# The first tap of each causal convolution, with its bias, moves from VectorE to ScalarE

**Profile.** The page is one execution under the profiler, slowest core; times in us unless marked ns, Lnnn a source line. Parts: engine busy times, 40 slices in busy tenths (PEclk is TensorE's granted clock), DMA queues, the critical chain, the costliest instruction groups (busy, mean ns, idle before and its releaser), DMA issues.

```text
span 1660.7 us, 21594 instructions
## 1 busy us (share of the span) xinstructions
PE 1578.0 (95%) x8022; PEld 1329.3 (80%) x8022; DVE 1036.5 (62%) x1313; ACT 856.5 (52%) x1004; POOL 74.1 (4%) x38
## 2 busy tenths in 40 slices
PE   5999999999999999999999999999999799889987
PEld 5888888788778887988888788778888688668876
DVE  5978875555664544778885655564553665666664
ACT  4556666454354444556666554354443555554463
POOL 0011111000000000011111000000000010001000
PEclk9999999999999999999999999999999899989999
DMA  6444444344455464444444434445545452436251
GB/s 225 153 153 149 136 150 167 134 152 152 151 189 194 158 206 150 178 152 152 140 141 170 147 139 152 152 162 210 193 166 221 171 181 102 156 123 231 101 186 47
DMA packets 40114, 265.47 MB, mean 160 GB/s; under 512 B 4407, under 2 KB 5592, under 8 KB 9560
## 3 DMA queue, kind: packets, MB, share of 16 engines
q1 hardware_dynamic: 37816, 259.89, 43.8%
q10 hardware_dynamic: 2208, 4.35, 0.7%
HBM read 262.39 MB, written 1.84 MB: 159 GB/s over the span
## 4 chain that ended last, share of the span: by engine, by line
PE 78%; DVE 8%; issue 6%; ACT 6%; DMA 1%; ACTq 0%; DVEq 0%; SPq 0%
PE ps L563 21%; PE ps L565 20%; PE ps L564 20%; PE ps L568 4%; ACT w_high L1067 3%; PE ps L841 2%; DVE scratch L1461 2%; PE ps L842 2%; PE ps L843 2%; DVE w_low L1461 2%; PE ps L695 2%; DVE conv L1554 1%; ACT w_high L1289 1%; PE ps L729 1%; DMA h<-in_x 1%
## 5 line engine op out<-in xcount | busy, mean ns | idle before, releaser
L1461 DVE TENSOR_TENSOR w_low<-w_raw,w_high 128x2048 fp32r<-128x2048 f32 (+2 forms) x252 | 567.3, 2255 | 485.2 <-ACT w_high L1067 407.3
L1067 ACT ACTIVATE w_high<-w_raw 128x2048 fp32r<-128x2048 f32 (+1 forms) x198 | 372.6, 1883 | 379.8 <-PE ps L565 359.1
L563 PE MATMUL ps<-w_high,u_high 128*128 128x512 f32 x1376 | 552.1, 401 | 13.2 <-DVE w_low L1461 8.5
L565 PE MATMUL ps<-w_high,u_low 128*128 128x512 f32 x1376 | 538.8, 392 | 0.0
L564 PE MATMUL ps<-w_low,u_high 128*128 128x512 f32 x1376 | 538.0, 391 | 0.0
L563 PEld LDWEIGHTS ps<-w_high,u_high 128*128 128x128 f32 x1376 | 260.0, 189 | 70.2 <-issue 7.5
L565 PEld LDWEIGHTS ps<-w_high,u_low 128*128 128x128 f32 x1376 | 259.5, 189 | 56.1
L564 PEld LDWEIGHTS ps<-w_low,u_high 128*128 128x128 f32 x1376 | 260.1, 189 | 52.8 <-issue 1.9
L563 PE MATMUL ps<-w_high,b_high 128*128 128x512 f32 x384 | 152.5, 397 | 1.9 <-issue 1.9
L565 PE MATMUL ps<-w_high,b_low 128*128 128x512 f32 x384 | 149.8, 390 | 0.0
L564 PE MATMUL ps<-w_low,b_high 128*128 128x512 f32 x384 | 149.5, 389 | 0.0
(11 more groups left out here) (238 smaller groups left out, 1453.0 us busy)
## 6 DMA issues: line engine op xcount, KB each, us to landing
w_raw<-in_stream SPq DMA_DIRECT2D x238, 1024.0 KB, 4.8
w_raw<-in_stream SPq DMA_DIRECT2D x10, 512.0 KB, 3.4
par<-in_pars SPq DMA_DIRECT2D x4, 265.0 KB, 5.0
ple_gain<-in_ple_g ACTq DMA_DIRECT2D x2, 512.0 KB, 6.1
scratch<-rev ACTq DMA_DIRECT2D x2, 512.0 KB, 8.3
w_raw<-in_stream SPq DMA_DIRECT2D x4, 256.0 KB, 2.5
out<-h SPq DMA_DIRECT2D x2, 512.0 KB, 2.6
scratch<-in_const SPq DMA_DIRECT2D x1, 768.0 KB, 6.9
```

The lines of the kernel that those rows point to most:

```text
L563: nc.tensor.matmul(o, hi, whi, start=start, stop=False, **kw)
L565: return nc.tensor.matmul(o, lo, whi, start=False, stop=stop, **kw)
L1067: nc.scalar.activation(WH[:, c % RING, 0:n], W[:, c % RING, 0:n], ACT.Copy).then_inc(high_ready, 1)
L1461: return nc.vector.tensor_tensor(out=o, in0=a, in1=b, op=op)
```

**Starting point.**

| what | value |
|---|---|
| time, median of 3 runs | 1659.84 us (1659.65 to 1662.24) |
| the profiled execution's own time | 1662.67 us |
| its span | 1660.7 us |
| granted TensorE clock, mean | 0.989 |
| TensorE busy | 1578.0 us (95%) |
| VectorE busy | 1036.5 us (62%) |
| ScalarE busy | 856.5 us (52%) |
| first taps (L1551), 48 in two layers | median 408 ns each |
| other taps (L1554), 144 in two layers | median 480 ns each |

**Reference program.**

```python
u = rms_norm(h, norm_mix[layer])
proj = u @ w_in[layer]
z, xbc, dt_raw, q, k, v, g_ssd, g_attn = jnp.split(proj, IN_SPLITS, axis=-1)
...
# in ssd_mixer
xbc = jax.nn.silu(causal_depthwise_conv(xbc, conv_w, conv_b)).astype(f32)   # 4 taps, 3072 channels
...
dt = jax.nn.softplus(dt_raw.astype(f32) + dt_bias.astype(f32))
y = ssd_chunked(xs, dt, a, bm, cm) + d_skip.astype(f32)[:, None] * xs
```

**Patch.** ScalarE gets four activations per tile, one for each group of 128 channels: Identity with the last tap's weight as scale and the convolution's bias as bias. They stand in slot 2i + 5 of ScalarE's list, behind that slot's split and, for the third tile, behind the two exponentials of the decays. VectorE waits for them (conv_first) in its part 1 and does taps 2, 1 and 0. The waits for the buffer conv to be free move from VectorE to ScalarE.

```diff
-VCH1, SCH1 = 75, 4
+VCH1, SCH1 = 69, 4
...
+        conv_first = signal("conv_first", 6)
...
                     for n, i in enumerate((0, 1) + XT):
+                        if c == 2 * i + 5:
+                            act.wait_ge(xbc_out.sem, xbc_out.at(l, n + 1))
+                            if n > 2:
+                                act.wait_ge(xt_ps.sem, xt_ps.at(l, n - 2))
+                            elif n:
+                                act.wait_ge(conv_act.sem, conv_act.at(l, n))
+                            for j in range(4):
+                                jj = (16, 20, 0, 4, 8, 12)[n] + j
+                                w = C_CW + TAPS * jj + TAPS - 1
+                                ins = nc.scalar.activation(conv[:, j, :], xpad[:, j, TAPS - 1:TAPS - 1 + S], ACT.Identity,
+                                                           bias=par[:, C_CB + jj:C_CB + jj + 1], scale=par[:, w:w + 1])
+                            ins.then_inc(conv_first.sem, 1)
                         if c == 2 * i + 6:
...
                     dve.wait_ge(xbc_out.sem, xbc_out.at(l, n + 1))
-                    if 1 <= n <= 2:
-                        dve.wait_ge(conv_act.sem, conv_act.at(l, n))
-                    elif n > 2:
-                        dve.wait_ge(xt_ps.sem, xt_ps.at(l, n - 2))
-                for k in ((), tuple(range(TAPS - 1, -1, -1)))[part]:
-                    for j in range(4):
-                        w = C_CW + TAPS * (j0 + j) + k
-                        if k == TAPS - 1:
-                            ins = nc.vector.tensor_scalar(conv[:, j, :], xpad[:, j, k:k + S], par[:, w:w + 1],
-                                                          par[:, C_CB + j0 + j:C_CB + j0 + j + 1], ALU.mult, ALU.add)
-                        else:
+                if part == 1:
+                    dve.wait_ge(conv_first.sem, conv_first.at(l, n + 1))
+                    for k in range(TAPS - 2, -1, -1):
+                        for j in range(4):
+                            w = C_CW + TAPS * (j0 + j) + k
                             ins = nc.vector.scalar_tensor_tensor(out=conv[:, j, :], in0=xpad[:, j, k:k + S],
                                                                  scalar=par[:, w:w + 1], in1=conv[:, j, :],
                                                                  op0=ALU.mult, op1=ALU.add)
-                    if k:
-                        chain.then(dve, ins)
-                if part == 1:
+                        if k:
+                            chain.then(dve, ins)
                     ins.then_inc(conv_done.sem, 1)
```

**Effect.** Change in run time: -0.16%.

In 20 runs each, the kernel with the change took 1658.22 us (median; 1656.5 to 1665.59) and the kernel before 1661.97 us (1659.23 to 1664.99). The ratio is 0.9984, with a 95% interval of 0.9976 to 0.9992. That is 0.16% faster, about 2.7 us, with an interval of 1.3 to 4.0 us. The medians lie further apart (3.75 us) than the means (1659.51 against 1662.07 us, 2.6 us), because six of the 20 times of the changed kernel are above 1662 us; the ratio goes with the means. The three runs known at the time of the prediction (median 1659.84 us) were from the lower part of a spread of almost 6 us.

A forecast was written before the change was run, and what follows sets the result against it. TensorE, busy 95% of the span, was taken to bound the kernel, its 7.8 us of stops the most to win. A gain of 2.0 us per layer, 4.0 in two, gave 1659.8 - 4.0 = 1655.8 us, range 1653.0 to 1659.0.

The forecast's parts named there:

- the two waits: TensorE's waits in the first layer's projection stage: for adt_l from 2.1 to 0.7 us, for the decays from 1.1 to none.
- x0's convolution would win nothing: Third convolution: ScalarE's first taps stand behind two exponentials that need the decays, so VectorE waits at its second tap.
- 2.0 us per layer: Projection stage: ScalarE's copy of scratch, which ended at 86.5 us, comes about 2.0 us sooner; 4.0 us in two layers.
- The terms as written: Projection stage: 1.4 us sooner from the first convolution, another 1.4 us from the second, the third different; summed as 2.0 us.
- the late tiles: Later convolutions: they hold up nothing on TensorE, so what they shed on VectorE is off the path.
- all four later convolutions off the path: Convolutions after the first two: they hold up nothing, so the work they shed on VectorE wins no time.
- about as late as if it had done the first: x0's convolution: VectorE reaches its second tap about as late as after its own first tap, and waits there.
- the term for ScalarE: First taps on ScalarE: one 128x256 activation takes 0.39 us, four about 1.5 us.
- the last step: Whole kernel: 4.0 us for two layers subtracted from 1659.8 us gives 1655.8 us; faster by over 0.2% has chance 0.62.
- The level: Whole kernel: the starting time of 1659.8 us from which the gain of 4.0 us was subtracted.
- The feared loss: ScalarE's queue: three late splits a layer, 1.3 us each, or a table reload; about 4 us loss, 1663.5 us; slower 0.06.

**Why the prediction came out partly right.**

**What the change did.** TensorE sets the time of this kernel (95% busy). Between 40 and 290 us of the kernel before it stands still only in the stage of the first three convolutions; the stage is measured from VectorE's split of the weight chunk in slot 4 to TensorE's transposes of x0's convolution. Of three waits there, 7.8 us in two layers, one shrank from 4.2 to 1.3 us, one of 1.1 us vanished, and the last grew from 2.5 to 4.4 us. The stage went from 45.86 and 46.02 us to 44.04 us in both layers, 3.80 us in all. The kernel became 2.7 us faster (0.16%, interval 0.08 to 0.24%), and in a second series of 11 runs 3.2 us (0.19%, 0.10 to 0.28%). With only the three late tiles moved the kernel was not faster (ratio 1.0004) and the stage as before. So the gain is made by the first taps of the first two tiles, B and C, which stand on VectorE ahead of the products of the time step and the decays: they brought the decays 2.88 us forward in the first layer's stage, of which the third tile, x0, gave 1.06 us back.

**Right: where the gain lies.** The prediction put the two waits at 0.7 us and zero, and the profile shows 0.67 and none. It said that x0's convolution would win nothing, as ScalarE does its first taps behind the wait for the decays, and summed 2.0 us per layer; the stage gave 1.8 to 2.0. This agreement is in part luck. The terms as written add up to 2.8 us (twice 1.4 for B and C, and nothing lost in x0), and no term takes off the other 0.8. The decays came 2.88 us sooner and x0 took 1.06 of it back, which leaves 1.82.

**Right: the late tiles.** For x1, x2 and x3 it said that nothing waits. Moved alone they changed nothing.

**Wrong: x0 was not free.** One sentence had all four later convolutions off the path, and another had VectorE reach x0's second tap "about as late as if it had done the first". It was 1.06 us later: the second tap started 2.61 us behind the start of VectorE's last operation for the decays (75.09 against 72.48), where before it was 1.55 (78.50 against 76.95). VectorE waited 2.38 us where its own tap takes 1.41. With x0 alone put back on VectorE the stage took 42.99 us in place of 44.04. With x0's taps on ScalarE but ahead of the wait for the decays it took 41.7, and the kernel ran at 0.9962 of the time before. Most of the 24 us of moved work could win nothing, as TensorE waited for VectorE's chain for only 7.8 us; of that, the largest part that the change left lying is this one wait in ScalarE's order, 2.3 us per layer of stage time.

**Wrong: the size of the term for ScalarE.** Four activations were put at about 1.5 us, from a copy of 0.39 us. They took 2.07, as the view of the tile conv in the changed kernel shows (ns: least, median, most):

```profile
L1147 ACT ACTIVATE conv<-xpad,par x48: 585/587/603, 44.5 to 837.3; 128x256 f32<-128x256 f32 x48
```

The copy has no per-partition operand; these have two, the weight and the bias. The trace of before had the price: between 40 and 110 us a 128x512 eviction with a scale taken from a tile took 708 ns on average (680 as the median of all 72), a copy of that shape 608 ns.

```profile
L1175 ACT ACTIVATE scratch<-ps,small 128x512 f32<-128x512 f32 x4 | 2.6, 708 | 0.0
L1182 ACT ACTIVATE scratch<-ps 128x512 f32<-128x512 f32 x1 | 0.6, 608 | 0.0
```

As an estimate from these rows, two such operands are 0.15 to 0.2 us, and 0.39 + 0.2 = 0.59. The Trainium skill, "ScalarE: Activation LUTs" (What ACT_TABLE_LOAD costs), gives 186 ns + 0.833 ns per element with immediates, 93 ns more for each pointer operand, and 93 ns of overlap between neighbours. As an estimate from that page, one of these takes 585 ns and four in a row 2.06 us; the trace agrees, with 587 ns and 2.07 us.

**Wrong: the last step, which carried the gain of the stage straight to the time.** The prediction subtracted 4.0 us from the time of the whole kernel and put all that lies outside the stage at nothing, without a reason; it gave 0.62 to a gain above 0.2%. The stage gave 3.8 us and the kernel 2.7 (1.3 to 4.0), in the second series 3.2 (1.7 to 4.7). As 3.8 is inside both intervals, the times do not show that a part of the gain was lost. What the profiles show is that the rest does not stay as it was. In each of three profiles with B, C and x0 on VectorE, a stretch of 3.4 us at half clock (1.2 GHz) stands in the second layer's stage, where TensorE would have waited anyway: it costs 0.16 us (46.02 against 45.86). In each of five profiles with B and C on ScalarE it stands at the start of the second layer, where the clock fell in or right behind a pause of TensorE of 2.1 to 2.6 us. There it is paid for: between the two stages the first profile of the changed kernel, with one such stretch more than the kernel before, took 591.15 us against 590.43, 0.7 us more. How many stretches there are differs from execution to execution too: two more profiles of the changed kernel took 589.88 and 594.28 us for that part, with one stretch and with three. Over all timed executions both kernels had a mean granted clock of 0.988, so the cost of the move on average stays open. What moves the stretch was not isolated either. The Trainium skill, "TensorE: Matmul & The Clock Gate" (Part 1: The HAM clock gate), has the clock follow how busy TensorE has recently been, with a phase that differs from run to run. The trace agrees in that two executions of the changed kernel had mean clocks of 0.987 and 0.990.

**The level.** The prediction subtracted from 1659.84 us, the median of three runs; 20 runs gave 1661.97. The time of 1658.22 us is inside its range of 1653 to 1659, but near its top: 2.1 of the 2.4 us by which it lies above 1655.8 are this starting value. Behind the second stage alone the profiles of one kernel differ by 3 us (937.7 and 940.8 us for the kernel before), with 30 and 36 us at half clock there. Six of 20 executions of the changed kernel took over 1662 us, at a granted clock of 0.984 to 0.986; the other 14 had 0.987 to 0.990. The forecast gain of 4.0 us is of the size of that spread.

**The feared loss** from late splits did not come. No function table was loaded for the new activations, and TensorE's waits for low parts, in the products with 128x512 tiles, did not grow (8.5 and 7.5 us in two profiles of the kernel before, 7.0, 8.6 and 7.0 us in three of the changed kernel).

**What to carry to other kernels.**

When work moves to an engine with idle time, look not at how idle it is but at what stands ahead of the work in its order: here four activations behind a wait for VectorE cost 2.3 us per layer, and the same four one step earlier cost nothing. Move only the pieces that stand ahead of a wait of the bounding engine, and price each piece with its operands, taken from a row of the same form. A gain of a quarter of a per cent is best read from the stage in the trace, since single times of the whole kernel spread by more.

**What the hardware showed that was not expected.**

- A per-partition scale and bias make a 128x256 activation 587 ns in place of 390. VectorE's tensor_scalar of the same shape, also with both from a tile, takes 408 ns, and four in a row 1.41 us against ScalarE's 2.07.
- A stretch of 3.4 us at half clock is nearly free where TensorE waits anyway (0.16 us) and paid for elsewhere (between the two stages 589.88 us with one, 591.15 with two and 594.28 with three, in profiles of one kernel). The place of one of them follows the kernel: at the second layer's start in five profiles of kernels with B and C on ScalarE, in the second layer's stage in three without.
- The length of the stage was reproduced to 0.01 us from profile to profile (44.04, 44.05 and 44.04 us), while whole times of the changed kernel lay up to 9 us apart.
